# Stick-breaking stage of a two-stack transformer kernel: order of raw scores, running sums and compressed-block products

## The chip, the cores and the metric

The kernel runs on one core of one Trainium2 chip. The metric is the device time of one execution in microseconds, taken as the median over runs. Work is shared by five engines, each with a queue of its own that is worked in order: PE (TensorE, matrix products into PSUM), DVE (VectorE), ACT (ScalarE), POOL (GpSimd) and SP (SyncE, which issues transfers). The engines meet at semaphores only.

## The reference

Two transformer stacks follow each other on 512 tokens of width 1024. The second stack has two layers, and each of these mixes by four kinds of attention; the first kind, stick-breaking attention over four heads of 64, and the compression of blocks for the third kind are what the stage in question computes:

```python
def one_block(args):                       # stick_breaking_attention
    qb, i = args
    z = jnp.einsum('bhqd,bhkd->bhqk', qb, k).astype(jnp.float32) * scale
    mask = kpos[None, :] < qpos[:, None]
    log_keep = jnp.where(mask, -jax.nn.softplus(z), 0.0)
    suffix = lax.cumsum(log_keep, axis=3, reverse=True) - log_keep
    a = jnp.where(mask, jnp.exp(jax.nn.log_sigmoid(z) + suffix), 0.0)
    return jnp.einsum('bhqk,bhkd->bhqd', a.astype(v.dtype), v)

def compress(t, pos, w1, w2):              # nsa_attention
    blocks = t[:, cmp_idx] + pos
    return jax.nn.gelu(blocks.reshape(b, n_cmp, CMP_LEN * d) @ w1) @ w2
```

The weight of a key for a query is the sigmoid of its raw score times the product of (1 - sigmoid) over all keys between the two. In logarithms that is the raw score minus the sum of the softplus of all keys from this one up to the query.

## The kernel before, in words

`build` runs `first_stack` and then `second_stack`. A layer of the second stack is `project_stage_b` (products with the input weights), `stick_stage` (L2299), `attend_stage_b` (the other three attentions), `out_stage_b` and `mlp_stage_b`. Each stage is a block with one instruction list per engine, written out by hand, and the order in a list is the order of execution. Semaphores are wrapped in `Signal`; `x.at(layer, n)` is the value after n events of this layer.

**Units.** `STICK_UNITS` (L2296) is a list of eight units g = 0 to 7: two pairs of heads (`it` = 0, 1), and for each the four tiles of 128 keys, `st` = 3, 2, 1, 0, from the last keys to the first. A unit holds scores transposed, keys on partitions and queries on columns, for the queries from its own tile on: `width(g)` is 128, 256, 384 and 512 columns for each of two heads. So a unit of st = 3 has 256 columns in all, and one of st = 0 has 1024. The scores of unit g lie in PSUM in `pair(g)`, the two banks 2 (g mod 3) and the next, so three units are in flight. `term(st)` is the part of the tile `sb_softplus` where the softplus of unit st lies; the second pair of heads uses it again.

**What is done for each unit.** PE: `z_term(g)` (L2354) writes the raw scores. DVE: `bound_of(g)` (L2493) copies them with an upper bound into `sb_log`. ACT: `log_term(g)` (L2430) takes exp and ln(1 + x) of these. DVE: `softplus_of(g)` (L2502) takes the maximum of the raw score and that, and masks the diagonal 128 columns. PE: `logits(g)` (L2366) adds to the raw scores in PSUM minus the sums of softplus: `tri` for the own tile, `neg_ones` for later keys, and the causal mask. ACT: `weights(g)` (L2437) takes exp into `sb_weights`. PE: `mix(g)` (L2385) multiplies by v into bank 6.

**Running sums.** The `neg_ones` product of unit st reads only `term(st + 1)`. That is enough as POOL (L2592 to L2602) has by then added to it, in place, `term(st + 2)` from its second tile of 128 queries on, which holds the sum of all later ones. POOL does so for st = 1 and st = 0, after `logits(g - 1)`, which still reads the plain term.

**Order of the lists.** PE: z(0), z(1), the products of `compress(0, 0)` and `compress(0, 1)`, and then for each g logits(g), z(g + 2), mix(g - 1), with `fold(0)` at g = 1, `compress(1, .)` at g = 4 and 5 and `fold(1)` at g = 6. z(g) for g of 3 or more waits for weights(g - 3), whose PSUM pair it takes over. DVE: bound(0), bound(1), the block tensor `xb` of the keys (four additions, L2523), softplus(0), the same four for the values, and then bound(g + 1), softplus(g) for each g; from g = 4 on softplus(g) also waits for logits(3). ACT: for each g log_term(g), weights(g - 1), and at g = 1 and 6 `parts`, which copies the result of `compress` out of PSUM. Weights of `compress` come through the ring of two slots that SP fills (L2327); a slot is filled again when its product is done.

After the loop DVE computes the gelu of the compressed blocks and copies a few operands, PE makes the last two small products (L2421, L2424), and the stage ends. The tile `y_b` holds the outputs of the four attentions in eight parts: `Y_SB`, written here, and from `Y_MB` = 2 on parts that `attend_stage_b` writes.

Of the kernel before, what the change touches and what calls it, by code (L numbers as in the profile page):

```python
# [24 lines left out]
ALU = mybir.AluOpType  # L25
# [3 lines left out]
P = 128  # L29
# [2016 lines left out]
Y_SB, Y_MB, Y_NS, Y_DF = 0, 2, 4, 6  # L2046
# [252 lines left out]
def stick_stage(nc, S, ring, layer, A, M):  # L2299
# [4 lines left out]
    ps, w, mm_done, plain, v, col, y = S["psum"], ring["tiles"], ring["mm_done"], M["plain"], M["v"], M["col"], M["y"]  # L2304
# [5 lines left out]
    xb, hg, hgv, summed = M["xb"], M["hg"], M["hgv"], S["pool_side"]  # L2310
    cmp_placed, cleared, parts_out, folded = (
        S[x] for x in ("cmp_placed", "sb_cleared", "parts_out", "folded"))
    base, mm_base, U = 12, 50, len(STICK_UNITS)
# [4 lines left out]
    def pair(g):  # L2318
        return ps[:, 2 * (g % 3):2 * (g % 3) + 2, 0:width(g)]

    def term(st):
        return sp_[:, :, (TB * st - P * (st * (st - 1) // 2)):(TB * st - P * (st * (st - 1) // 2)) + TB - P * st]

    with nc.Block() as block:
# [6 lines left out]
        def _(pe):  # L2331
# [34 lines left out]
            def logits(g):  # L2366
                it, st = STICK_UNITS[g]
                n = width(g)

                pe.wait_ge(softplus.sem, softplus.at(layer, 2 * (g + 1)))  # L2370
                if st <= 1:

                    pe.wait_ge(summed.sem, summed.at(layer, 2 * it + 2 - st))
                pass_waits(pe, S)
                for hh in range(2):
                    out = ps[:, 2 * (g % 3) + hh, 0:n]
                    if st < 3:
                        nc.tensor.matmul(out[:, P:n], M["neg_ones"][:, :], term(st + 1)[:, hh, :],
                                         start=False, stop=False, skip_group_check=True)
                    nc.tensor.matmul(out[:, 0:P], ident_r, mask_r, start=False, stop=False, skip_group_check=True)  # L2380
                    mm = nc.tensor.matmul(out, M["tri"][:, :], term(st)[:, hh, :], start=False, stop=True,
                                          skip_group_check=True)
                mm.then_inc(logit.sem, 1)
# [15 lines left out]

            z_term(0)  # L2400
            z_term(1)
            compress(0, 0)
            compress(0, 1)
            for g in range(U + 1):
                if g < U:
                    logits(g)
                if 2 <= g + 2 < U:
                    z_term(g + 2)
                if g >= 1:
                    mix(g - 1)  # L2410
                if g == 1:
                    fold(0)
                if g in (4, 5):
                    compress(1, g - 4)
                if g == 6:
                    fold(1)
# [66 lines left out]
        def _(dve):  # L2483
# [31 lines left out]

            bound_of(0)
            bound_of(1)
            for kv in range(2):
                rows = slice(64 * kv, 64 * kv + 64)
                for t in range(2):  # L2520
                    for half in range(2):

                        last = nc.vector.tensor_tensor(  # L2523
                            xb[64 * t:64 * t + 64, kv, 8 * half:8 * half + 8, :],
                            tokens[rows, t, :, half:half + N_CMP],
                            pos[rows, t, 8 * half:8 * half + 8].unsqueeze(2).to_broadcast([64, 8, N_CMP]), ALU.add)
                last.then_inc(blocks_in.sem, 1)
                if kv == 0:
                    softplus_of(0)
            for g in range(1, U):  # L2530
                if g + 1 < U:
                    bound_of(g + 1)
                softplus_of(g)
                if g == 5:

                    dve.wait_ge(mixed.sem, mixed.at(layer, 4))
                    nc.vector.tensor_copy(y[:, Y_SB, :], ps[:, 6, :]).then_inc(stored.sem, 1)
# [54 lines left out]
        @block.gpsimd  # L2592
        def _(pool):

            for g, (it, st) in enumerate(STICK_UNITS):
                if st > 1:
                    continue

                pool.wait_ge(logit.sem, logit.at(layer, g))
                pass_waits(pool, S)  # L2600
                onto = term(st + 1)[:, :, P:]
                nc.gpsimd.tensor_tensor(onto, onto, term(st + 2), ALU.add).then_inc(summed.sem, 1)  # L2602


def attend_stage_b(nc, S, layer, M):
# [47 lines left out]
    with nc.Block() as block:  # L2653
# [197 lines left out]
        def _(act):  # L2851
# [59 lines left out]

            load_ln_and_exp(nc, act)

            act.wait_ge(cleared.sem, cleared.at(layer, 4 + 1))
            act.wait_ge(side_pe.sem, side_pe.at(layer, GATES_T))
            nc.scalar.activation(M["gate_rows"][0:12, :], ps[0:12, 4, :], ACT.Copy).then_inc(side_act.sem, 1)

# [30 lines left out]
        def _(dve):  # L2948
# [33 lines left out]
            def split_maxima(n):  # L2982
# [3 lines left out]
                if n:  # L2986

                    dve.wait_ge(turned.sem, turned.at(layer, n))
                else:

                    dve.wait_ge(cleared.sem, cleared.at(layer, 4 + 2))
                by_tile = top[:, :, 0:4].rearrange("p h i -> p i h")
                first = HALF_ROW if UNITS_B[n].get("half") else 0
                hi, lo = (top_turned[:, :, x:x + DH + 1:DH] for x in (first, first + 1))
# [181 lines left out]
def second_stack(nc, G, A, h_all, out):  # L3176

    h = h_all[:, :, META:TA]
    with ExitStack() as ctx:
# [5 lines left out]
        def signal(name, per_layer, step=1):  # L3185
            return Signal(sem(name), per_layer, step)
# [21 lines left out]
        for name, (a, b) in CONSTS_B.items():  # L3208
# [29 lines left out]
            sb_logit=signal("sb_logit", 8), sb_weight=signal("sb_weight", 8), sb_mixed=signal("sb_mixed", 8),  # L3238
            sb_stored=signal("sb_stored", 1), y_high=signal("y_high_b", len(LATE_Y)),
            side_pe=signal("side_pe", 8), side_act=signal("side_act", 9), side_dve=signal("side_dve", 21),  # L3240
            gate_pe=signal("gate_pe", 6), gate_out=signal("gate_out", 6), pool_side=signal("pool_side", 4 + 2))
        U = len(UNITS_B)
        for name, per in (("scored", U * STEPS_B), ("maxed", U * STEPS_B), ("joined", U), ("split_top", 2 * U), ("turned", U),
                          ("rows_out", U), ("score_t", U * STEPS_B), ("biased", U * STEPS_B), ("probs", U * STEPS_B),
# [314 lines left out]
```

## Time and profile before

| what | value |
|---|---|
| median of 3 runs | 3023.29 us (3022.91 to 3026.4) |
| profiled execution, its own time | 3026.57 us |
| its span, first to last instruction | 3024.8 us |
| mean granted clock of TensorE | 0.954 of 2.4 GHz |
| PE, DVE, ACT, POOL busy | 94%, 47%, 35%, 8% of the span |

The profile is that of one execution, and its durations are compared with its own time. A timeline has one row for instructions of one kind in succession on an engine, with the start in us from the span's start, the busy time, and in brackets the idle time ahead of it with what ended it. A product of fp32 operands shows as two matmul instructions, so a product for two heads is a row of four (x4). Busy times of neighbouring matmuls overlap by some hundredths of a microsecond, so start to start is the better measure of what one costs. PEclk in a row of windows is the granted clock as a share of 2.4 GHz.

### The profile page before, as it was taken

How to read it: one execution, taken by the hardware profiler on the slowest of the kernel's cores; microseconds unless marked ns; L12 is line 12 of the kernel's file. 1: busy time of each engine (PE TensorE's matmuls, PEld its weight loads, DVE VectorE, ACT ScalarE, POOL GpSimd, SP SyncE). 2: the span in 40 equal slices, each digit the busy share in tenths (PEclk: the TensorE clock that was granted, in tenths of full speed). 3: DMA queues.
4: the chain of work that ended last, by engine and by line, in shares of the span. 5: the costliest groups of instructions: out<-in, count | busy, mean ns of one | idle time of the engine just before them, and what ended most of it. 6: DMA issues, size and time to landing. Idle time of an engine off the chain costs nothing. (4 is left out here: it accounts for less than half of the span.)

```text
span 3024.8 us, 45263 instructions
## 1 busy us (share of the span) xinstructions
PE 2837.8 (94%) x17978; PEld 2415.0 (80%) x17978; DVE 1430.6 (47%) x2279; ACT 1062.9 (35%) x1478; POOL 244.5 (8%) x218
## 2 busy tenths in 40 slices
PE   7999899999999989999898889999989888999998
PEld 6986899998896889999786546788878654678886
DVE  3643577732673267772333654433333355443342
ACT  3244434322333443432323333423332333342232
POOL 1001200010100120001100022000010002200001
PEclk9989999999998999999999889999999988999999
DMA  3200322221220132222322001222222200122222
GB/s 122 98 29 29 119 97 83 88 94 69 89 84 1 57 119 89 91 89 87 125 94 84 29 1 56 84 97 98 97 94 100 84 29 1 47 82 96 97 97 111
DMA packets 44780, 236.98 MB, mean 78 GB/s; under 512 B 4894, under 2 KB 14750, under 8 KB 21872
## 3 DMA queue, kind: packets, MB, share of 16 engines
q1 hardware_dynamic: 34976, 222.09, 20.8%
q10 hardware_dynamic: 9680, 13.17, 1.3%
q8 instruction: 86, 1.41, 0.2%
q14 instruction: 38, 0.31, 0.0%
HBM read 233.09 MB, written 11.59 MB: 81 GB/s over the span
## 5 line engine op out<-in xcount | busy, mean ns | idle before, releaser
L161 PE MATMUL psum<-u_up_a_hi,w_a_hi 128*128 128x264 f32 x1408 | 378.5, 289 | 16.7 <-DVE u_up_a_lo L1883 15.6
L162 PE MATMUL psum<-u_up_a_lo,w_a_hi 128*128 128x264 f32 x1408 | 374.3, 286 | 0.0
L152 DVE TENSOR_TENSOR w_mlp_b_lo<-ring,w_mlp_b_hi 128x1024 fp32r<-128x1024 f32 x128 | 157.0, 1226 | 332.1 <-ACT w_mlp_b_hi L145 332.1
L152 DVE TENSOR_TENSOR w_a_lo<-ring,w_a_hi 128x1024 fp32r<-128x1024 f32 (+1 forms) x154 | 187.7, 1220 | 214.9 <-ACT w_a_hi L145 212.4
L164 PE MATMUL psum<-u_up_a_hi,w_a_lo 128*128 128x264 f32 x1408 | 287.1, 285 | 0.0
L161 PEld LDWEIGHTS psum<-u_up_a_hi,w_a_hi 128*128 128x128 f32 x1408 | 266.1, 189 | 23.5 <-issue 14.6
L145 ACT ACTIVATE w_a_hi<-ring 128x1024 fp32r<-128x1024 f32 (+1 forms) x154 | 161.4, 1049 | 299.2 <-PE psum L164 298.0
L162 PEld LDWEIGHTS psum<-u_up_a_lo,w_a_hi 128*128 128x128 f32 x1408 | 265.8, 189 | 0.5
L145 ACT ACTIVATE w_mlp_b_hi<-ring 128x1024 fp32r<-128x1024 f32 x128 | 135.6, 1060 | 302.6 <-PE psum L164 302.0
L164 PEld LDWEIGHTS psum<-u_up_a_hi,w_a_lo 128*128 128x128 f32 x1408 | 220.4, 190 | 0.0
L161 PE MATMUL psum<-u_up_b_hi,w_mlp_b_hi 128*128 128x512 f32 x512 | 201.5, 394 | 9.7 <-DVE u_up_b_lo L494 9.7
L162 PE MATMUL psum<-u_up_b_lo,w_mlp_b_hi 128*128 128x512 f32 x512 | 201.0, 393 | 0.0
L164 PE MATMUL psum<-u_up_b_hi,w_mlp_b_lo 128*128 128x512 f32 x512 | 200.9, 392 | 0.0
L161 PE MATMUL psum<-hid_b_hi,w_mlp_b_hi 128*128 128x512 f32 x512 | 199.3, 389 | 0.0
L164 PE MATMUL psum<-hid_b_hi,w_mlp_b_lo 128*128 128x512 f32 x512 | 199.2, 389 | 0.0
L162 PE MATMUL psum<-hid_b_lo,w_mlp_b_hi 128*128 128x512 f32 x512 | 199.2, 389 | 0.0
L161 PE MATMUL psum<-u_in_a_hi,w_a_hi 128*128 128x264 f32 x608 | 166.4, 293 | 23.6 <-DVE u_in_a_lo L1425 15.0
L162 PE MATMUL psum<-hid_a_lo,u_up_a_hi 128*128 128x264 f32 x660 | 173.9, 284 | 0.0
L161 PE MATMUL psum<-hid_a_hi,u_up_a_hi 128*128 128x264 f32 x660 | 173.3, 283 | 0.0
L162 PE MATMUL psum<-u_in_a_lo,w_a_hi 128*128 128x264 f32 x608 | 165.3, 291 | 0.0
L1857 DVE SCALAR_TENSOR_TENSOR y_a<-y_a,cols_a 128x528 f32<-128x528 f32 x176 | 135.4, 769 | 25.5 <-DVE y_a L1852 7.3
L161 PEld LDWEIGHTS psum<-u_in_a_hi,w_a_hi 128*128 128x128 f32 x608 | 118.3, 195 | 26.3 <-issue 23.3
(453 smaller groups left out, 6366.4 us busy)
## 6 DMA issues: line engine op xcount, KB each, us to landing
ring<-in_wup SPq DMA_DIRECT2D x44, 1024.0 KB, 4.8
ring<-in_wup_b SPq DMA_DIRECT2D x32, 1024.0 KB, 4.8
ring<-in_wdown_b SPq DMA_DIRECT2D x32, 1024.0 KB, 4.8
ring<-in_win SPq DMA_DIRECT2D x22, 1024.0 KB, 4.9
ring<-in_wdown SPq DMA_DIRECT2D x32, 704.0 KB, 4.0
ring<-in_win_b SPq DMA_DIRECT2D x12, 1024.0 KB, 4.8
near_copies<-near_rows ACTq DMA_DIRECT2D x2, 4608.0 KB
ring<-in_wout SPq DMA_DIRECT2D x8, 1024.0 KB, 4.9
```

The lines of the kernel that those rows point to most:

```text
L145: nc.scalar.activation(W["hi"][:, buf, 0:n], W["tiles"][:, slot, at:at + n], ACT.Copy).then_inc(W["w_hi"].sem, 1)
L152: nc.vector.tensor_tensor(W["lo"][:, buf, 0:n], W["tiles"][:, slot, at:at + n], W["hi"][:, buf, 0:n].bitcast(F32), ALU.subtract).then_inc( ...
L161: nc.tensor.matmul(out[c], a_hi, b_hi, start=start, stop=False)
L162: nc.tensor.matmul(out[c], a_hi, b_lo, start=False, stop=False)
L164: mm = nc.tensor.matmul(out[c], a_lo, b_hi, start=False, stop=stop)
L1857: nc.vector.scalar_tensor_tensor(out=cv[:, j, :], in0=z_pad[:, j, tap:tap + TA], scalar=wcol[tap], in1=cv[:, j, :], op0=ALU.mult, op1=ALU. ...
```

## The change

All of it is in `stick_stage`, but for the counts of one semaphore.

1. PE issues z(2) together with z(0) and z(1), and from then on z(g + 2) ahead of logits(g) and not behind it. The waits of z stay as they are.
2. The two `compress(0, .)` products follow logits(0); they stood ahead of it.
3. POOL writes the running sums to a place of their own, `earlier(st)`, two parts of `y_b` that are not in use yet (`Y_MB` and the next). The plain terms stay, so POOL waits for softplus(g - 1) and no longer for logits(g - 1). For st = 0 it makes two additions in place of one, the second behind a wait for the sum of st = 1.
4. logits(g) reads the next term's first tile from `term(st + 1)` and the rest from `earlier(st)`: where st is 1 or 0, two `neg_ones` products per head in place of one, over the same columns.
5. DVE's four additions for the values' block tensor follow softplus(3); they stood behind softplus(0).
6. POOL's semaphore counts six events a layer here and not four, so two later waits count from six.

```diff
@@ stick_stage
+    def earlier(st):
+
+        at = Y_MB + st
+        return y[:, at, :].rearrange("p (h c) -> p h c", h=2)[:, :, 0:P * (2 - st)]
...
@@ PE, logits(g)
                 if st <= 1:
 
-                    pe.wait_ge(summed.sem, summed.at(layer, 2 * it + 2 - st))
+                    pe.wait_ge(summed.sem, summed.at(layer, (3 * it + 1, 3 * it + 3)[1 - st]))
...
                     if st < 3:
-                        nc.tensor.matmul(out[:, P:n], M["neg_ones"][:, :], term(st + 1)[:, hh, :],
+                        nc.tensor.matmul(out[:, P:2 * P], M["neg_ones"][:, :], term(st + 1)[:, hh, 0:P],
+                                         start=False, stop=False, skip_group_check=True)
+                    if st < 2:
+                        nc.tensor.matmul(out[:, 2 * P:n], M["neg_ones"][:, :], earlier(st)[:, hh, :],
                                          start=False, stop=False, skip_group_check=True)
...
@@ PE, order
             z_term(0)
             z_term(1)
-            compress(0, 0)
-            compress(0, 1)
+            z_term(2)
             for g in range(U + 1):
+                if g >= 1 and g + 2 < U:
+                    z_term(g + 2)
                 if g < U:
                     logits(g)
-                if 2 <= g + 2 < U:
-                    z_term(g + 2)
+                if g == 0:
+                    compress(0, 0)
+                    compress(0, 1)
                 if g >= 1:
                     mix(g - 1)
...
@@ DVE, order
             bound_of(0)
             bound_of(1)
-            for kv in range(2):
+            def blocks(kv):
...
-                if kv == 0:
-                    softplus_of(0)
+
+            blocks(0)
+            softplus_of(0)
             for g in range(1, U):
                 if g + 1 < U:
                     bound_of(g + 1)
                 softplus_of(g)
+                if g == 3:
+                    blocks(1)
...
@@ POOL
-                pool.wait_ge(logit.sem, logit.at(layer, g))
+                pool.wait_ge(softplus.sem, softplus.at(layer, 2 * g))
                 pass_waits(pool, S)
-                onto = term(st + 1)[:, :, P:]
-                nc.gpsimd.tensor_tensor(onto, onto, term(st + 2), ALU.add).then_inc(summed.sem, 1)
+                onto = earlier(st)
+                if st == 1:
+                    nc.gpsimd.tensor_tensor(onto, term(2)[:, :, P:], term(3), ALU.add).then_inc(summed.sem, 1)
+                else:
+                    nc.gpsimd.tensor_tensor(onto[:, :, 0:P], term(1)[:, :, P:2 * P], term(2)[:, :, 0:P],
+                                            ALU.add).then_inc(summed.sem, 1)
+
+                    pool.wait_ge(summed.sem, summed.at(layer, 3 * it + 1))
+                    nc.gpsimd.tensor_tensor(onto[:, :, P:], term(1)[:, :, 2 * P:], earlier(1), ALU.add).then_inc(summed.sem, 1)
...
@@ attend_stage_b (and the same with + 2), second_stack
-            act.wait_ge(cleared.sem, cleared.at(layer, 4 + 1))
+            act.wait_ge(cleared.sem, cleared.at(layer, 6 + 1))
...
-            gate_pe=signal("gate_pe", 6), gate_out=signal("gate_out", 6), pool_side=signal("pool_side", 4 + 2))
+            gate_pe=signal("gate_pe", 6), gate_out=signal("gate_out", 6), pool_side=signal("pool_side", 6 + 2))
```

## Rows read from the trace of the kernel before

**Rows 1.** The page: busy time, share of the span and instructions of each engine
```profile
PE 2837.8 (94%) x17978; PEld 2415.0 (80%) x17978; DVE 1430.6 (47%) x2279; ACT 1062.9 (35%) x1478; POOL 244.5 (8%) x218
```

**Rows 2.** PE timeline, layer 0: start us, us, instructions [idle before, releaser]
```profile
1631.16 0.93 PE L2362 MATMUL psum<-plain 64*128 64x128 f32 x8 [1.00 <-PEq L2125]
1634.88 3.52 PE L2339 MATMUL psum<-ring,cmp_blocks 128*31 128x256 f32 x32 [2.79 <-DVE cmp_blocks L2523]
...
1642.58 0.77 PE L2378 MATMUL psum<-sb_softplus,consts 128*128 128x128 f32 x2 [2.41 <-DVE sb_softplus L2513]
...
1645.83 2.08 PE L2362 MATMUL psum<-plain 64*128 64x512 f32 x4
...
1650.73 0.67 PE L2378 MATMUL psum<-sb_softplus,consts 128*128 128x256 f32 x2 [1.53 <-DVE sb_softplus L2513]
...
1656.05 0.88 PE L2378 MATMUL psum<-sb_softplus,consts 128*128 128x384 f32 x2 [1.70 <-DVE sb_softplus L2513]
...
1661.90 0.30 PE L2380 MATMUL psum<-fixed_b 128*128 128x128 f32 x1 [0.95 <-DVE sb_softplus L2513]
...
1662.74 0.92 PE L2362 MATMUL psum<-plain 64*128 64x384 f32 x4
...
1665.93 0.46 PE L2378 MATMUL psum<-sb_softplus,consts 128*128 128x128 f32 x2 [0.27 <-DVE sb_softplus L2513]
...
1667.64 1.13 PE L2362 MATMUL psum<-plain 64*128 64x512 f32 x4
...
1669.06 1.07 PE L2339 MATMUL psum<-ring,cmp_blocks 128*31 128x256 f32 x16
1671.58 0.67 PE L2378 MATMUL psum<-sb_softplus,consts 128*128 128x256 f32 x2 [1.45 <-DVE sb_softplus L2513]
...
1674.12 0.65 PE L2396 MATMUL psum<-sb_weights,v_tm 128*64 128x256 f32 x4
...
1675.74 0.88 PE L2378 MATMUL psum<-sb_softplus,consts 128*128 128x384 f32 x2 [0.40 <-issue]
...
1679.14 0.87 PE L2396 MATMUL psum<-sb_weights,v_tm 128*64 128x384 f32 x4
1680.47 1.08 PE L2396 MATMUL psum<-sb_weights,v_tm 128*64 128x512 f32 x4 [0.47 <-ACT sb_weights L2443]
```

**Rows 3.** Windows: length, busy time and instructions by engine, PEclk, DMA share, GB/s
```profile
1642.50:1648.30 5.80, 5.72 (x18) 3.25 (x18) 0.26 (x1) 1.10 (x2) 0.72 (x1) 0.50 0.17 71
1650.00:1684.00 34.00, 26.61 (x144) 13.67 (x144) 17.70 (x41) 12.73 (x19) 3.26 (x3) 1.00 0.18 63
...
1690.00:1702.00 12.00, 10.98 (x72) 9.28 (x72) 6.78 (x24) 4.22 (x8) 0.00 (x0) 0.50 0.01 1
2444.00:2464.00 20.00, 18.98 (x128) 16.62 (x130) 10.62 (x38) 6.56 (x12) 0.32 (x1) 0.50 0.00 1
```

**Rows 4.** Timelines of DVE, ACT and POOL in the same stretch of layer 0
```profile
1635.32 0.42 DVE L2513 TENSOR_TENSOR sb_softplus<-sb_softplus,consts 128x256 f32<-128x256 f32 x1
1635.77 2.13 DVE L2523 TENSOR_TENSOR cmp_blocks<-plain,cols_b 64x248 f32<-64x248 f32 x4
...
1673.91 0.43 DVE L2513 TENSOR_TENSOR sb_softplus<-sb_softplus,consts 128x256 f32<-128x256 f32 x1
...
1653.44 0.81 ACT L2443 ACTIVATE sb_weights<-psum 128x768 f32<-128x768 f32 x1 [2.00 <-PE psum L2381]
...
1671.56 1.06 ACT L2435 ACTIVATE sb_log<-sb_log 128x1024 f32<-128x1024 f32 x1
...
1679.31 1.02 ACT L2443 ACTIVATE sb_weights<-psum 128x1024 f32<-128x1024 f32 x1 [2.19 <-PE psum L2381]
...
1653.53 1.27 POOL L2602 TENSOR_TENSOR sb_softplus<-sb_softplus 128x512 f32<-128x512 f32 x1 [6.72 <-PE psum L2381]
```

**Rows 5.** PE timeline, layer 1: first and last instruction of the walk
```profile
2388.62 0.93 PE L2362 MATMUL psum<-plain 64*128 64x128 f32 x8 [1.00 <-PEq L2125]
...
2439.61 1.08 PE L2396 MATMUL psum<-sb_weights,v_tm 128*64 128x512 f32 x4 [0.47 <-ACT sb_weights L2443]
```

More of the change, by code:

```diff
@@ L2989, in split_maxima @@
                 else:
-                    dve.wait_ge(cleared.sem, cleared.at(layer, 4 + 2))
+                    dve.wait_ge(cleared.sem, cleared.at(layer, 6 + 2))
                 by_tile = top[:, :, 0:4].rearrange("p h i -> p i h")
```

## The prediction

> **What bounds the kernel now.** The page first: the matmul engine is busy 94% of the span [rows 1], so time is won only where it idles or runs at its lower clock. The change touches one stage, stick_stage, which runs once in each of the two layers of the second stack. Its PE timeline in layer 0 [rows 2] is read next. From the first raw score (z_term(0), 1631.16) to the last product with v (mix(7), 1680.47) it takes 49.31 us, and the brackets show nine idle pieces: 2.79, 2.41, 1.53, 1.70, 0.95, 0.27, 1.45, 0.40 and 0.47, together 11.97 us. Six of them (2.41 to 1.45) stand in front of logits(g), and their releaser is the mask of the softplus on VectorE. The reason is a loop in the engine orders: PE issues z_term(g+2) only after logits(g), VectorE takes bound_of(g+2) before softplus_of(g+1), and logits(g+1) needs softplus(g+1). So a score that arrives late holds back a softplus whose own inputs were ready.
>
> The window view adds the clock [rows 3]: from 1642.5 to 1648.3 the granted clock is 0.50 (1.2 GHz), from 1650 to 1684 it is 1.00 (2.4 GHz), although PE is busy only 26.61 of 34 us there. At the low level logits(1) took 3.25 us (1642.58 to 1645.83) and z_term(3) 2.08; their twins logits(5) and z_term(7) took 1.71 (1665.93 to 1667.64) and 1.13. The 32 compress products took 3.52, twice 16 later ones at 1.07 make 2.14 [rows 2]. Low clock so costs 1.4 + 1.5 + 1.0 = 3.9 us in layer 0.
>
> Layer 1 is the same stage again, 2388.62 to 2439.61, or 50.99 us [rows 5], 1.7 longer.
>
> **The change, part by part.** Names: L is logits, z the raw scores, w the weights (exp on ScalarE), S the softplus with its mask.
>
> 1. **z(g+2) ahead of L(g).** Nothing is added, the loop above is cut. In its place PE waits in front of z(g+2) for w(g-1), which frees its PSUM pair, and L(g) is queued behind that wait. The new loop is L(g) → w(g) → z(g+3) → L(g+1), with mix(g-1) under w. From L's end to w's start passes 0.17 us (1679.14 to 1679.31, [rows 2, 4]) and from w's end to PE 0.14 (1680.33 to 1680.47). The waits left over, walking the eight units:
>  - before L(0): S(0) ends at 1635.74 on VectorE [rows 4], so L(0) starts at 1635.88. z(0), z(1), z(2) end at about 1632.9 (0.93 for two, and z(2) three quarters of z(7)'s 1.13). Idle 2.95. This is the old 2.79 with another name: compress, which stood there, now follows L(0).
>  - before z(3), L(1), z(4), L(2): none by the sum. L(0) and compress(0) end at 1640.3 (step 2), then z(3) 1.05 and L(1) 1.71 to 1643.05, mix(0) and fold(0) 0.9 more to 1643.95, and z(4) 0.4 to 1644.4, where L(2) may start. On the other side ScalarE copies the compress result (0.5 with its wait) before it may do the logarithm of unit 2 (twice 0.85, by columns from 1.06 at 1024), then S(2) takes 1.4 (0.95 by columns, mask 0.43) and its signal 0.14: 1644.2. This is the tightest place, slack 0.2 us. w(1) is done at 1643.8.
>  - before z(5): 0.17 + w(2) 0.81 + 0.14, less mix(1) 0.6 (mix(5)'s 0.65 less its overlap) [rows 2, 4]: 0.5.
>  - before z(6): 0.17 + 1.02 + 0.14 less mix(2) 0.8 (mix(6)'s 0.87 less its overlap): 0.5.
>  - before z(7): none, mix(3) and half of compress(1) lie there.
>  - before L(7): the copy behind compress(1), the logarithm and S(7) took from 1670.13 (1669.06 + 1.07) to 1674.34 (1673.91 + 0.43) [rows 2, 4], and 0.14 to PE makes 4.35. Meanwhile PE does L(6), 2.54 (1671.58 to 1674.12), then mix(5) and fold(1), together 1.2: 0.6 left.
>  - before mix(7): 0.5, as now.
>  Together 5.05, against 11.97: **6.9 us less idle time a layer.**
>
> 2. **Clock.** After its 2.95 us of idle PE begins low, as it does today after 2.79, so L(0) (+0.7) and part of compress (+0.7) are slow: the twin L(4) takes 0.84 at full clock (1661.90 to 1662.74) and compress 2.14, and the level rises again where it did today, some 3.5 us after work resumes; 1.4 instead of 3.9, **2.5 less**. That L(1) and z(3) then run at 1.00 I infer from [rows 3]: with 22% idle the level stayed full from 1650 on, and the new order leaves some 6% after L(0). But the level was low at L(1) in both layers, so I take a quarter of L(1)'s and z(3)'s 2.5 as lost all the same, 1.3 us over both layers. The Trainium skill, TensorE: Matmul & The Clock Gate, section What's actually happening, has the slow level as the default, released by activity, and says that the point of release varies between runs. By that rule alone a layer could lose the whole 2.5 by chance.
>
> 3. **The split ones-matmul.** L at st = 1 and 0 has one matmul more per head, the columns being the same. L(4) takes 0.84, L(5) 1.71, L(6) 2.54, L(7) 3.40 (1675.74 to 1679.14) [rows 2]. L(5) has one matmul more per head than L(4) and 256 columns more, and pays 0.87; L(6) and L(7) have 256 columns more each and pay 0.83 and 0.86. So a further matmul costs between 0 and 0.02; bounds 0 and 0.1. I take 0.02 for each of the eight a layer on PE's path: **0.2 us more.**
>
> 4. **POOL's sums.** Three instructions instead of two per half: one of 0.7 as before, and two of 0.7 (half the elements each) for the one of 1.27 [rows 4]. They start from S instead of from L. The first is ready 5 us before L(2) asks; the last pair begins at S(2), 1644.1, and ends at 1645.7, where L(3) comes at 1648.8 (1644.4 + L 2.5 + mix 0.6 + wait 0.5 + z 0.7); in the second half, walked the same way, 1662.9 against 1666.2. Slack 3 us, so nothing. They now run under VectorE instructions; today's runs from 1653.53 to 1654.80 beside one. If that cover went, L(3) and L(7) would each pay at most 1.5. The removed gain: only L(7) waits for POOL today, the 0.40 already counted.
>
> 5. **blocks(1) behind softplus(3).** About 2.1 us of VectorE, now under L(3) (3.4 us) [rows 4]. bound(5) starts 0.7 late, and its logarithm waits for w(3) some 3 us later in any case: nothing. The compress products moved behind L(0) cost no column. The ring's feed on SP is released some 2 us later at the first pair and earlier at the last; the next weights are wanted 17 us on: nothing. The wait counts 6+1 and 6+2 only renumber.
>
> **Sum.** Layer 0: 6.9 + 2.5 - 0.2 = 9.2. Layer 1 starts from a stage 1.7 longer with the same work, so 10.9. Both 20.1, less 1.3: 18.8 us. What follows the stage starts when mix(7) and the vector tail are done; that tail needs about 6 us from S(7) and ends just before mix(7)'s copy, so the whole is passed on. The profiled execution took 3026.57 us (span 3024.8), which gives 3007.8. The median shown is 3.3 lower, 3023.29, so 3004.5.
>
> **Rivals.**
>  - **B, the low clock comes back** at L(1) and z(3) in both layers: 20.1 - 5.0 = 15.1, or 3008. For it: in both layers the level fell after the first compress. Against: PE then sat idle for 2.41, which the new order removes. The next stage adds to the doubt: it runs at 0.50 for 20 us in layer 1 [rows 3], in layer 0 for 12, so its luck is worth up to half of 8, 4 us, either way.
>  - **C, the wait changes hands**: ScalarE's order puts log(g+1) ahead of w(g), so where log is late, z and L behind it are too. It decides as soon as log(g+1) ends after L(g). My walk has log(2) 0.5, log(3) 1.2 and log(7) 0.1 us ahead. If in six units w slipped by one 1.06 us half of a logarithm [rows 4], 6.4 us a layer come back: saved 20.1 - 12.8 = 7.3, or 3016. Against: bound and logarithm of a unit (3.3 at 1024 columns) are shorter than L beside them (3.4).
>  - **D, the change doesn't cut the loop**: PE reaches z(g+2) before w(g-1) and L(g) waits as long as before. 3023. Against: today's w starts 0.2 us after L ends, and the wait for S is longer than w in all wide units.
>  - **E, slower through the clock.** The stage now begins with matmuls between two waits. PE's work in it is 49.31 - 11.97 - 3.9 = 33.4 us at full clock, 31.6 without the three first z. If the level stayed at 0.50 throughout, that would grow by 0.9 of itself (3.25 for 1.71), 28 us instead of today's 3.9: 24 more against 6.9 won, 17 slower a layer, 3057. It decides from about 17 us of low level in the stage; today it is 9. Against: 34 us at 1.00 today with more gaps.
>
> **How the numbers follow.** My forecast 0.72, B 0.14, C 0.08, D 0.03, E 0.03. About 0.2%, 6 us, can be told from no change: my forecast, B and C are beyond it, D within, E slower. So faster 0.94, same 0.03, slower 0.03. Range: the best end has full clock at L(0) and compress too (2.8), nothing lost to chance (1.3) and the next stage at its better level (2 of the 4): 24 to 25 saved, 2999. The other end takes B, a matmul price of 0.1 (1.2 more), 2 us lost in the next stage and 1 us of signals left out: about 10.9 saved, 3012, rounded up to 3013. That leaves C, D and E out, 14 in 100.
>
> **What would show it.** In the timeline after: z(2) right behind z(1); L(0) near 4.7 us from the stage's start; compress after it; no softplus as releaser of PE but before L(0) and L(7), and ScalarE's weights before z(5), z(6) and mix(7), 0.5 each; POOL's sums ended 3 us before they are used; clock 1.00 from L(1) on; first z to mix(7) about 40 us in both layers. A stage of 43 us or more with 0.50 in it is B; with softplus or weights waits of over 1 us at four or more units, C; a stage unchanged in length, D.

## The result, and the profile after

The changed kernel takes 3012.99 us in the median of 9 runs (3006.82 to 3029.04). The kernel before, run beside it, takes 3025.96 (9 runs, 3016.39 to 3035.64). The ratio is 0.9958, 95% interval 0.9941 to 0.9975: 12.7 us less, between 7.6 and 17.9. The forecast was 18.8 us less, outside that interval. A second measurement of the same kernel (after_again, below) gave 0.9946 (0.9927 to 0.9965), 16.3 us less, between 10.6 and 22.1, and this interval holds the forecast. So the kernel is faster, as foreseen. Both measurements together put it at some 14 us less, give or take 4, and 18.8 lies at the edge of that.

The profiled execution took 3011.93 us with a span of 3010.2, against 3026.57 and 3024.8 before; the mean granted clock is 0.954 in both. The page's first row, as [rows 1] of before:
```profile
PE 2837.0 (94%) x18010; PEld 2418.0 (80%) x18010; DVE 1429.2 (47%) x2279; ACT 1061.7 (35%) x1478; POOL 244.9 (8%) x222
```
PE has 32 instructions more (the split ones-matmul), POOL 4, and the busy times are the same.

PE's timeline, layer 0, as [rows 2]. These are the first instructions, all five with idle time ahead of them, and the start of the next stage:
```profile
1637.49 1.57 PE L2367 MATMUL psum<-plain 64*128 64x128 f32 x12 [1.00 <-PEq L2125]
1642.21 0.30 PE L2388 MATMUL psum<-fixed_b 128*128 128x128 f32 x1 [3.15 <-DVE sb_softplus L2523]
...
1643.05 2.96 PE L2344 MATMUL psum<-ring,cmp_blocks 128*31 128x256 f32 x32
1645.94 1.74 PE L2367 MATMUL psum<-plain 64*128 64x512 f32 x4
...
1654.42 0.70 PE L2367 MATMUL psum<-plain 64*128 64x256 f32 x4 [0.47 <-ACT sb_weights L2453]
...
1659.84 0.92 PE L2367 MATMUL psum<-plain 64*128 64x384 f32 x4 [0.47 <-ACT sb_weights L2453]
...
1672.13 0.46 PE L2383 MATMUL psum<-sb_softplus,consts 128*128 128x128 f32 x2 [0.60 <-DVE sb_softplus L2523]
...
1675.55 0.87 PE L2404 MATMUL psum<-sb_weights,v_tm 128*64 128x384 f32 x4
1676.88 1.08 PE L2404 MATMUL psum<-sb_weights,v_tm 128*64 128x512 f32 x4 [0.47 <-ACT sb_weights L2453]
...
1680.66 0.60 PE L2814 MATMUL psum<-ident,gates 128*12 128x128 f32 x4 [1.66 <-PEq L2329]
```
The three first scores are one row of 12. From there to mix(7) it takes 39.39 us instead of 49.31. The idle pieces are 3.15, 0.47, 0.47, 0.60 and 0.47, in sum 5.16 instead of 11.97, and the softplus mask releases PE in two places only, L(0) and L(7).

POOL's sums, second half of layer 0:
```profile
1667.53 0.72 POOL L2618 TENSOR_TENSOR y_b<-sb_softplus 128x256 f32<-128x256 f32 x1 [3.75 <-DVE sb_softplus L2523]
1668.21 0.73 POOL L2622 TENSOR_TENSOR y_b<-sb_softplus,y_b 128x256 f32<-128x256 f32 x1
```
The last is done at 1668.94, 3.2 us before L(7) begins.

The window view: first z to mix(7), and then the first 25 us of the next stage, for layer 0 and for layer 1 (length, busy time and instructions of PE, PEld, DVE, ACT, POOL, PEclk, DMA share, GB/s):
```profile
1637.50:1676.90 39.40, 34.24 (x222) 19.20 (x222) 25.56 (x52) 19.65 (x32) 4.29 (x6) 0.96 0.29 107
1680.70:1705.70 25.00, 23.98 (x166) 19.45 (x166) 13.84 (x51) 8.25 (x14) 0.90 (x2) 0.59 0.01 2
2391.50:2429.30 37.80, 32.62 (x222) 18.76 (x222) 25.57 (x52) 19.68 (x32) 4.28 (x6) 1.00 0.30 112
2433.10:2458.10 25.00, 23.87 (x166) 18.94 (x166) 13.83 (x51) 8.31 (x14) 0.89 (x2) 0.61 0.00 1
```
and the same 25 us of the kernel before, which continue [rows 3]:
```profile
1684.20:1709.20 25.00, 23.36 (x180) 18.03 (x182) 15.85 (x56) 9.77 (x15) 0.98 (x2) 0.73 0.00 1
2443.40:2468.40 25.00, 23.98 (x166) 19.50 (x166) 13.82 (x51) 8.24 (x14) 0.92 (x2) 0.59 0.00 1
```
As the level is 0.50 or 1.00, the time at 0.50 in a window is 2 x (1 - PEclk) x its length. PEclk has two decimals, so such a time is good to a hundredth of the window's length: 0.4 us for a stage, 1.6 for 160 us. In the stage that is 3.2 us in layer 0 and none in layer 1. In the 25 us behind it, it is 20.5 and 19.5 (before: 13.5 and 20.5). PE does the same work there and is busy nearly all the time; at 0.50 it only gets through less of it (166 instructions, against 180).

**Where the time went.** From the first z to the start of the next stage, the two stages took 53.09 and 54.76 us before and take 43.17 and 41.53 now: 23.1 us saved. The span fell by 14.6. The other 8.5 lie in code that the change does not touch: layer 0's stage begins at 1637.49 instead of 1631.16 (6.3 later), the stretch between the two stages takes 6.5 us longer, and the rest after the second 4.3 less. The first of these is ahead of the changed code and can't be its doing; the second begins with the 25 us above. So 6.3 of the 8.5 us are the scatter of one execution. This one profile does not show what the change does behind its stage; the experiments below have to.

### The profile page after: what moved, and what is told of

The parts are those of the page before. It is cut to its first block and busy times, and to the rows that moved or that the text cites. A ratio compares the mean times of both kernels' runs of the same rounds, so it can differ in the third digit from the quotient of the medians.

```text
span 3010.2 us, 45331 instructions
## 1 busy us (share of the span) xinstructions
PE 2837.0 (94%) x18010; PEld 2418.0 (80%) x18010; DVE 1429.2 (47%) x2279; ACT 1061.7 (35%) x1478; POOL 244.9 (8%) x222
## 5 line engine op out<-in xcount | busy, mean ns | idle before, releaser
L161 PEld LDWEIGHTS psum<-u_up_a_hi,w_a_hi 128*128 128x128 f32 x1408 | 266.1, 189 | 23.9 <-issue 14.6
```

The costliest lines, as they stand in the source:

```text
L161: nc.tensor.matmul(out[c], a_hi, b_hi, start=start, stop=False)
```

## The experiments

All ratios are to the kernel before on the same chip. Two questions: which part gave the gain, and who took back a part of it. Theories: the forecast's own (the order of the scores is everything, the rest costs nothing and the stage's gain is passed on); that a moved part costs something; and that the clock behind the stage depends on the change.

### Parts alone

**scores_alone**: of the change, the order of the scores only.
```
             z_term(1)
+            z_term(2)
             compress(0, 0)
...
+                if g >= 1 and g + 2 < U:
+                    z_term(g + 2)
                 if g < U:
                     logits(g)
-                if 2 <= g + 2 < U:
-                    z_term(g + 2)
```


> The kernel before with z(2) issued with z(0) and z(1), and z(g+2) ahead of logits(g), and nothing else. Theory 1 (the order of the scores is the whole gain): first z to mix(7) takes 39 to 41 us in both layers, as in the changed kernel (39.4 and 37.8), and the time is 13 to 20 us below the kernel before; POOL's sum in place, after logits(2) and logits(6), ends at most 0.2 us before PE asks for it. Rival (the sums had to leave the path too): PE waits for POOL about 1 us before logits(3) and logits(7), so the stage is 41.5 us or more, and the gain half.

**sums_alone**: the kernel before with POOL's sums in their own place, started from the softplus, and the split ones-matmul.
```
-                pool.wait_ge(logit.sem, logit.at(layer, g))
+                pool.wait_ge(softplus.sem, softplus.at(layer, 2 * g))
...
-                onto = term(st + 1)[:, :, P:]
+                onto = earlier(st)
```


> The kernel before with only POOL's sums in a place of their own and the split ones-matmul. Theory 1: the 0.40 us in front of logits(7) goes, the split costs 0 to 0.2 us a layer; stage 49 to 51 us as before, time within 0.1% of before. Rival (the sums were half of the gain): stage 47 us or less.

**moves_alone**: the kernel before with compress(0) behind L(0) and blocks(1) behind softplus(3).
```
-            compress(0, 0)
-            compress(0, 1)
             for g in range(U + 1):
                 if g < U:
                     logits(g)
+                if g == 0:
+                    compress(0, 0)
+                    compress(0, 1)
```


> The kernel before with only the compress products behind logits(0) and the values' blocks behind softplus(3). Theory 1: z(2) still follows logits(0) and compress, no loop is cut; logits(0) starts 1 to 1.5 us earlier, z(2) no earlier as compress now stands between; stage 49 to 52 us, time within 0.15% of before, rather slower. Rival (the moves bring some of the gain): stage 47 us or less.

**sums_in_place**: the changed kernel with the sums where they were.
```
-                pool.wait_ge(softplus.sem, softplus.at(layer, 2 * g))
+                pool.wait_ge(logit.sem, logit.at(layer, g))
...
-                onto = earlier(st)
+                onto = term(st + 1)[:, :, P:]
```


> The changed kernel with POOL's sums put back in place, behind logits(g-1), one ones-matmul per head again. Theory 1: POOL has 1.75 us between the end of logits(2) and the start of logits(3), and 1.8 before logits(7), and needs 0.17 + 1.27 + 0.14 = 1.6; so the stage stays within 0.3 us of the changed kernel's 39.4 and 37.8 at equal clock, and the time within 0.1%. Rival: PE waits for POOL before logits(3) or logits(7) by 0.5 us or more, stage 40.5 us or more at full clock.

Measured: scores_alone 0.9904 (0.988 to 0.9927), sums_alone 0.9983 (0.9964 to 1.0003), moves_alone 1.0019 (0.9998 to 1.004), sums_in_place 0.993 (0.9908 to 0.9953). The order of the scores alone gives 29 us, twice what the whole change gives and more than the 13 to 20 us expected. sums_in_place is 0.3% faster than the changed kernel where 0.1% at most was expected, though the two intervals overlap. The sums' new place gives nothing that can be told from none; the moves give nothing, or cost.

What the sums' place is worth inside the stage is read from the wait before L(7), in sums_in_place and then in scores_alone:
```profile
1663.11 0.89 PE L2383 MATMUL psum<-sb_softplus,consts 128*128 128x384 f32 x2 [0.74 <-DVE sb_softplus L2520]
```
```profile
1663.01 0.88 PE L2383 MATMUL psum<-sb_softplus,consts 128*128 128x384 f32 x2 [0.74 <-DVE sb_softplus L2519]
```
0.74 with the sums in place, 0.60 in the changed kernel: 0.14 us a layer. The releaser is the softplus in both. What differs is its last instruction, the mask, which took 0.55 us in sums_in_place, where POOL's addition ran at the same time, and 0.42 in the changed kernel, where POOL was done by then:
```profile
1662.41 0.55 DVE L2520 TENSOR_TENSOR sb_softplus<-sb_softplus,consts 128x256 f32<-128x256 f32 x1
1661.41 1.27 POOL L2612 TENSOR_TENSOR sb_softplus<-sb_softplus 128x512 f32<-128x512 f32 x1 [3.23 <-PE psum L2386]
```
```profile
1671.56 0.42 DVE L2523 TENSOR_TENSOR sb_softplus<-sb_softplus,consts 128x256 f32<-128x256 f32 x1
```
So the sums in place don't hold PE up themselves here; they slow the mask.

The moves, in the PE timeline of moves_alone:
```profile
1637.40 0.45 PE L2380 MATMUL psum<-fixed_b 128*128 128x128 f32 x1 [3.79 <-DVE sb_softplus L2514]
...
1638.95 3.64 PE L2339 MATMUL psum<-ring,cmp_blocks 128*31 128x256 f32 x32
1642.52 1.38 PE L2362 MATMUL psum<-plain 64*128 64x384 f32 x4
...
1646.19 0.46 PE L2378 MATMUL psum<-sb_softplus,consts 128*128 128x128 f32 x2 [2.29 <-DVE sb_softplus L2514]
```
With only two scores ahead, PE waits 3.79 instead of 2.79 at the start, and 2.29 instead of 2.41 before L(1). The loop was not cut, so the moves only bring the compress products later. The first stage even takes 54.0 us, 2 more than the longest expected, as it runs longer at 0.50.

The stage is as long in scores_alone as in the changed kernel, but what follows is not. scores_alone, stage and the 25 us behind it, layer 0, then those of layer 1:
```profile
1628.60:1667.70 39.10, 34.27 (x204) 18.32 (x204) 26.22 (x52) 19.57 (x32) 4.10 (x4) 0.96 0.30 108
1671.50:1696.50 25.00, 23.26 (x184) 17.15 (x184) 16.73 (x60) 9.74 (x15) 0.95 (x2) 0.80 0.00 1
2415.70:2440.70 25.00, 23.19 (x184) 17.10 (x184) 16.73 (x60) 9.74 (x15) 0.94 (x2) 0.80 0.00 1
```
10 us at 0.50 behind each stage, against 20.5 and 19.5. This is where the two kernels part, so the next runs asked whether it repeats and what sets it.

### Again, and further changes of the order

**after_again** and **scores_alone_2** are the changed kernel and scores_alone once more, unaltered.

> The changed kernel once more, unaltered. Theory 1 (the stage gained about 20 us, and what differed in the first measurement was low-clock time elsewhere, by chance): ratio to before 0.9925 to 0.9965, and the span outside the two stages is 2804 us plus 0.47 of the low-clock time there, within 1.5 us. Theory 2 (the changed stage leads the next stage into a longer low stretch, each time): 24 us or more of low clock in the 40 us behind each of the two stages, and the ratio stays at 0.9958 or above.

> Only the order of the scores changed, once more, beside the changed kernel on one chip. Theory 1: within 0.15% of the changed kernel, since its stage is as long (39.1 against 39.4 and 37.8) and the rest is the same code; 10 us of low clock behind the stages was chance, so 10 to 26 now. Theory 3 (the moves and the new place of the sums cost something): again 0.3% or more below the changed kernel, with shorter low stretches behind both stages.

**further**: the changed kernel with blocks(0) behind softplus(1), compress(0) behind L(1), fold(0) and parts(0) at g = 2, and parts(1), ScalarE's copy behind compress(1), ahead of weights(6).
```
-                if g == 0:
+                if g == 1:
                     compress(0, 0)
                     compress(0, 1)
...
-            blocks(0)
             softplus_of(0)
...
+                if g == 1:
+                    blocks(0)
```


> The changed kernel with the keys' block additions behind softplus(1), the first two compress products and their copy one unit later, and the second copy behind the logarithm of unit 7. Theory 1: logits(0) at 4.0 instead of 4.7 us, logits(2) 2 us earlier, the 0.6 us before logits(7) gone: stage 36 to 38 us, 3 to 6 us off the time of the changed kernel. Rival: the work moved meets the next unit (compress then stands before z(4)), stage as long as now.

**end_only**: the changed kernel with only the early parts(1) of it; on ScalarE, parts is the copy of the compress result.
```
+                if g == 7:
+                    parts(1)
                 weights(g - 1)
...
-                if g in (1, 6):
-                    parts(g // 6)
+                if g == 1:
+                    parts(0)
```


> The changed kernel with only the second copy out of PSUM moved behind the logarithm of unit 7 on ScalarE. Theory 1: logits(7) no longer waits for softplus(7), 0.6 us a layer shorter (38.8 at equal clock), time within 0.1%. Rival: fold(1) or the gelu chain behind the copy becomes late, and the stage's end moves out.

**compress_first**: the changed kernel with compress(0) back ahead of the loop.
```
             z_term(2)
+            compress(0, 0)
+            compress(0, 1)
...
-                if g == 0:
-                    compress(0, 0)
-                    compress(0, 1)
```


> The changed kernel with the two compress products ahead of logits(0) again; all else as changed. Theory A (where compress stands decides how the clock runs in the stage and behind it, the sums and the blocks decide nothing): like scores_alone, ratio 0.988 to 0.993, stage 39 us with 3.4 us of low clock in it, and the two following stages with 90 us of low clock or less in their first 160 us, both layers together (changed kernel 112 and 119, scores_alone 82 and 89). Theory B (the new place of the sums or of the blocks makes the difference): like the changed kernel, ratio 0.9946 or above and 105 us or more of low clock there.

**scores_end**: scores_alone with the edit of end_only.

> Only the order of the scores changed, and the second copy out of PSUM behind the logarithm of unit 7 on ScalarE. Theory A: stage 38.4 us (0.7 less than scores_alone), the low clock behind the stage moves with the new end and may be longer or shorter; ratio 0.988 to 0.993. Rival: the end of the stage is set by the vector tail, stage no shorter.

Measured: after_again 0.9946 (0.9927 to 0.9965), scores_alone_2 0.9916 (0.9889 to 0.9943), further 0.9912 (0.9885 to 0.994), end_only 0.9934 (0.9911 to 0.9956), compress_first 0.9909 (0.9877 to 0.9941), scores_end 0.9911 (0.988 to 0.9942). Both repeats fall inside the intervals of the first measurements: scores_alone does better than the changed kernel, though on one chip their intervals overlap. Parts(1) ahead of the weights takes the wait before L(7) away in end_only and further. In scores_end the stage gets only 0.16 us shorter, since now POOL's sum in place is what L(7) waits for, 0.57 us. So the sums' new place is worth something only once that other wait is gone.

The profiles add a pattern in when the level falls behind the stage. In the changed kernel it falls within 1 us of the next stage's start in both layers of both profiles. after_again, the 25 us behind the stages of layers 0 and 1:
```profile
1680.10:1705.10 25.00, 23.96 (x166) 19.46 (x166) 13.74 (x51) 8.28 (x14) 0.96 (x2) 0.59 0.00 1
2435.80:2460.80 25.00, 23.83 (x166) 19.01 (x166) 13.77 (x51) 8.32 (x14) 0.96 (x2) 0.61 0.00 1
```
It does so in both layers of sums_in_place too (0.6 us behind the start in each) and in moves_alone (0.8 and 1.2). In scores_alone, its repeat and scores_end it falls 5.4 to 5.8 us behind the start, 6 times in 6. compress_first has one of each, 5.6 in layer 0 and -0.8 in layer 1:
```profile
1674.50:1699.50 25.00, 23.13 (x184) 17.22 (x184) 16.74 (x60) 9.69 (x15) 0.90 (x2) 0.80 0.00 1
2424.90:2449.90 25.00, 23.87 (x166) 18.99 (x166) 13.80 (x51) 8.32 (x14) 0.92 (x2) 0.61 0.01 1
```
One of each is also what the kernel before has (5.4, then 0.6), and sums_alone and further. In end_only the level is low for some 3 us at the start, returns, and falls again 6.6 and 6.9 us behind it. The early fall is followed by 17 to 20.5 us at 0.50, the late one by 10 to 14. So the pattern goes with the place of the compress products, but not in every stage, and compress_first's 99 us at 0.50 behind both stages lie between what its two theories expected (90 or less, 105 or more), while its time is that of scores_alone.

### Filling PE's idle time

These add products that compute nothing that is used: their target in PSUM is overwritten by the next product that uses it. Their only purpose is what they do to the clock.

**fill** has three of them (two matmul instructions each) behind z(2) in the changed kernel, in the wait before L(0), and **scores_fill** two in scores_alone, ahead of compress(0).
```
             z_term(2)
+            for _ in range(3):
+                nc.tensor.matmul(ps[:, 6, :], M["tri"][:, :], plain[:, 0, :], start=True, stop=True)
```


> The changed kernel with three products of 512 columns more on PE, into a bank not in use, in its 3 us of idle time ahead of logits(0); they compute nothing that is used. Theory A: no low clock in the stage in any layer, stage 37.8 us, as in the one stage of the changed kernel that had none; what stands behind the stage then still begins badly (20 us of low clock), so the ratio is 0.001 below the changed kernel's only. Rival: the level falls all the same, stage 39.4 or, if the filling delays logits(0), more.

> Only the order of the scores changed, and two products of 512 columns more on PE in its 2 us of idle time ahead of compress; they compute nothing that is used. Theory A: the level does not fall in the stage, compress takes 2.1 us in place of 3.5, stage 37.5 us; if the fall merely comes later, behind the stage, the ratio stays at 0.990 to 0.993. Rival: filling does not hold the level, stage 39 us.

**fill_end** has two at the end of the changed kernel's stage, **fill_end_long** four, and **fill_both** has those of fill and of fill_end.
```
             mm.then_inc(projected.sem, 1)
+            for _ in range(2):
+                nc.tensor.matmul(ps[:, 5, :], M["tri"][:, :], plain[:, 0, :], start=True, stop=True)
```


> The changed kernel with two products of 512 columns more on PE at the end of the stage, under the last copies of the other engines; they compute nothing that is used. Theory A (the level falls at the border of the stages because PE has little to do there): it falls 3 us or more into the next stage instead of within 1 us of its start, the low stretch there is 10 to 14 us and not 20.5, ratio 0.989 to 0.993. Rival (chance): as the changed kernel, 0.9946 to 0.9958.

> The same with four such products, so that the stage ends 1.7 us later than in the changed kernel. Theory A: stage to next stage 1.7 us longer in each layer, but still no slower than the changed kernel, as the low stretch behind is shorter by 7 to 10 us in each. Rival: 3 to 4 us slower than the changed kernel.

> The changed kernel with three products more ahead of logits(0) and two more at the end of the stage. Theory A: no low clock in the stage (37.8 us) and 10 to 14 us at the start of the next; ratio 0.987 to 0.991. Rival: as fill, 0.9894, or worse since the end was good there without filling.

Measured: fill 0.9894 (0.986 to 0.9927), scores_fill 0.994 (0.9916 to 0.9964), fill_end 0.9911 (0.9881 to 0.9941), fill_end_long 0.9912 (0.988 to 0.9943), fill_both 0.9886 (0.9858 to 0.9915). fill does better than expected: its stages are 37.8 us long, as foreseen, but behind them the level is low for 13.5 us of the first 25 and not for 20, and the ratio is 0.005 below the changed kernel's and not 0.001.

**scores_fill** is scores_alone with a shorter stage, and its ratio is higher (0.994 against 0.9904 and 0.9916), though the intervals overlap. Stage and next 25 us of its layer 0:
```profile
1631.40:1669.90 38.50, 34.63 (x210) 18.33 (x211) 26.63 (x52) 19.71 (x32) 4.11 (x4) 1.00 0.29 110
1673.60:1698.60 25.00, 23.83 (x166) 19.02 (x166) 13.75 (x51) 8.31 (x14) 0.97 (x2) 0.60 0.00 1
```
The filler keeps the stage at 1.00, and then the level is gone at the start of the next one, 20 us of it where scores_alone has 10.

**fill_end** and **fill_end_long** make the stage longer. The end of layer 0's stage in fill_end:
```profile
1675.37 1.94 PE L2438 MATMUL psum<-plain,consts 128*128 128x512 f32 x4
1677.60 0.60 PE L2816 MATMUL psum<-ident,gates 128*12 128x128 f32 x4 [0.30 <-PEq L2329]
```
PE's idle time at the border is 0.30 us where it was 1.66. The 25 us behind it, layers 0 and 1:
```profile
1677.60:1702.60 25.00, 23.42 (x190) 17.24 (x192) 16.73 (x60) 9.95 (x16) 0.94 (x2) 0.80 0.01 2
2423.00:2448.00 25.00, 23.23 (x184) 17.16 (x184) 16.74 (x60) 9.77 (x15) 0.98 (x2) 0.80 0.00 1
```
10 us at 0.50 in each, and the fall comes 7.1 and 5.7 us behind the start. fill_end_long holds PE for 3.65 us, and the row of layer 1 stays at 1.00 all through:
```profile
1678.02 3.65 PE L2438 MATMUL psum<-plain,consts 128*128 128x512 f32 x8
```
```profile
1682.00:1707.00 25.00, 23.42 (x180) 18.17 (x182) 15.88 (x56) 9.70 (x15) 0.91 (x2) 0.73 0.01 2
2434.00:2459.00 25.00, 21.55 (x214) 15.69 (x214) 18.71 (x68) 11.26 (x18) 1.21 (x3) 1.00 0.01 1
```
From the first z to the next stage it takes 46.41 and 45.27 us, 2.1 and 2.2 longer than after_again, and yet it is faster than after_again by 0.0034. The two intervals overlap from 0.9927 to 0.9943, so this one pair alone would not decide. fill_end says the same, and so do the rows: the two kernels with filler at the end stand together at 0.991, give or take 0.0025, and the changed kernel's two measurements at 0.9953, give or take 0.0013.

**fill_both** is the fastest, 2995.53 us (6 runs) beside 3029.55 of the kernel before, and beats both kernels. Its layer 0:
```profile
1635.56 2.84 PE L2412 MATMUL psum<-plain,consts 128*128 128x512 f32 x6
1638.80 0.30 PE L2388 MATMUL psum<-fixed_b 128*128 128x128 f32 x1 [0.40 <-DVE sb_softplus L2527]
...
1639.64 1.93 PE L2344 MATMUL psum<-ring,cmp_blocks 128*31 128x256 f32 x32
```
```profile
1634.10:1671.80 37.70, 35.33 (x226) 19.71 (x226) 25.52 (x52) 19.63 (x32) 4.30 (x6) 1.00 0.30 112
1676.00:1701.00 25.00, 23.40 (x190) 17.22 (x190) 16.74 (x60) 9.95 (x16) 0.96 (x2) 0.80 0.01 2
```
The filler behind z(2) took nothing from L(0), which still waits for softplus, and compress takes 1.93 instead of 2.96.

### All of it in one table

For each profile: both stages, first z to mix(7); time at 0.50 in the first 160 us behind each stage, both layers together; what these two would save; and what the runs gave. The third column is worked out: what the stages up to the start of the next one save against 107.8 us before, plus 0.47 times what the second column is below 102. The 0.47 is fitted: over the profiles without filler at the end, the span outside the two stages is 2805 us plus 0.47 times its time at 0.50, within 1.6 us. The rule was found after the first runs, and the later ones agree with it. The second column is good to 2 us.

| kernel | stages, us | us at 0.50 behind | would save, us | measured, us |
|---|---|---|---|---|
| before | 49.3, 51.0 | 102 | | |
| moves_alone | 54.0, 51.1 | 109 | -8 | -6 |
| sums_alone | 48.8, 52.9 | 93 | 3 | 5 |
| after | 39.4, 37.8 | 112 | 18 | 13 |
| after_again | 40.5, 39.3 | 118 | 13 | 16 |
| scores_fill | 38.4, 38.4 | 125 | 13 | 18 |
| end_only | 38.5, 38.6 | 102 | 23 | 20 |
| sums_in_place | 40.8, 40.9 | 106 | 17 | 21 |
| scores_alone_2 | 39.1, 39.1 | 90 | 27 | 25 |
| further | 39.3, 36.5 | 109 | 21 | 27 |
| scores_end | 39.0, 38.9 | 90 | 28 | 27 |
| fill_end | 40.7, 39.4 | 90 | 25 | 27 |
| fill_end_long | 40.5, 39.4 | 83 | 25 | 27 |
| compress_first | 39.1, 39.0 | 99 | 24 | 28 |
| scores_alone | 39.1, 39.1 | 83 | 31 | 29 |
| fill | 37.8, 37.8 | 96 | 27 | 32 |
| fill_both | 37.8, 38.0 | 80 | 34 | 34 |

Every kernel with the new order of the scores has stages of 36.5 to 40.9 us; their measured gains go from 13 to 34 us, and it is mostly the column of the clock behind the stage that sorts them (over these 14 rows its correlation with the measured gain is -0.78, that of the stages' length -0.28). The measured numbers carry some 6 to 10 us of uncertainty either way, and single profiles are one execution each: the two of the changed kernel would save 18 and 13 where the runs gave 13 and 16.

## Why the prediction was right or wrong

- **Idle time (step 1): right.** 5.16 us where 5.05 was forecast, and each piece where it was put: 3.15 (2.95) before L(0), 0.47 twice (0.5) before z(5) and z(6), 0.60 (0.6) before L(7), 0.47 before mix(7). L(0) starts 4.72 us from the stage's start. scores_alone shows that the cut loop is the source of it: it has the short stage without any of the rest. C did not occur, nor did D.
- **Clock in the stage (step 2): right in size, not in place.** Four stages of the changed kernel (39.4, 37.8, 40.5, 39.3) have 3.2, 0, 6.5 and 3.1 us at 0.50; their mean of 39.2 us stands against the forecast's 40 and 50.2 before. The step put the low level at L(0) and the first part of compress. In the profile after, layer 0, L(0) took 0.84 us (1642.21 to 1643.05), as at full clock, and the low level lay in compress and z(3). They took 2.96 and 1.74 us, against 1.93 and 1.13 in layer 1, where the level did not fall: 1.6 us lost, where the step had 1.4. (Its 2.14 for compress at full clock adds two rows that each overlap their neighbour, and is 0.2 too long.) B, the low level at L(1) and z(3) too, came in part: z(3) was slow in two of the four stages, L(1) in none. E did not occur.
- **Split matmul (step 3): right.** L(6) and L(7) take 2.61 (1667.71 to 1670.32) and 3.42 (1672.13 to 1675.55), against 2.54 and 3.40.
- **POOL's sums (step 4): right.** Done 3.2 us ahead of L(7). What they gain, 0.40 was counted, is 0.14 a layer by sums_in_place, and nothing in the time.
- **"What follows the stage starts when mix(7) and the vector tail are done ... so the whole is passed on": here it failed.** The first half is right: the next stage starts 3.78 us after mix(7) begins, before and after, and in the profile the gain up to that start was 23.1 us, 3 more than the 20.1 summed. But the sum put what the next stage makes of it at nothing, and left it to chance ("its luck is worth up to half of 8, 4 us, either way"). In four stages of four the changed kernel lost the level within 1 us of the border; the kernel before did so in one of two. Over 160 us behind each stage, both layers together, 10 to 16 us more at 0.50 than before, times 0.47, are 5 to 8 us. With 20 to 23 us saved up to the border that leaves 13 to 18, where 13 and 16 were measured. That this next stage can be worth more than the shortfall is shown by experiment: fill_end and fill_end_long add matmul work at the border and nothing else, the level then holds 5 to 7 us into the next stage or through its first 25 us, and they are faster although their stages are longer. How large the loss is against the kernel before rests on one profile of it.
- **Step 5, "The compress products moved behind L(0) cost no column": true of columns, and no ground for calling the move free.** With it (changed) and without it (compress_first) the ratio is 0.9946 to 0.9958 and 0.9909, with stages of the same length within a microsecond or two. sums_in_place and scores_alone point the same way (0.993 and 0.9904), but their intervals overlap, and they differ in the place of the values' block additions as well. By what way a move at the start of the stage shifts the fall 40 us later stays open: one of compress_first's two stages still fell early.
- **The range's upper end** had 2 us for the next stage, and C, D and E outside. The median of the 9 runs lies at that end. Up to 8 us of next stage on the losing side would have been the honest bound, as layer 1 before stood at 20.5 us of low level there and nothing said that layer 0 would not join it.

## What to carry to other kernels

Where PE bounds, a shorter stage is worth what the stage behind it makes of it: read the granted clock on both sides of the border and price what the next stage costs at the other level. Issue a product whose inputs are ready ahead of one that waits, and add moves that only seem free one at a time, each with its own measurement. Where PE must idle just ahead of a stretch that runs at the low level, a few products more in the gap can pay for themselves, as in fill and fill_end; they need not, as scores_fill shows, so this too is measured each time.

## What was not expected of the hardware

- PE can be busy nearly all the time and its clock still be low. In the 25 us behind the stage of layer 0 PE was busy for 23.98 us at a mean of 0.59 in the changed kernel, and for 23.26 us at 0.80 in scores_alone. The instructions are the same; one execution stayed at 0.50 for 20 us of them and the other for 10. The Trainium skill, TensorE: Matmul & The Clock Gate, section What's actually happening, has activity release the throttle. fill_end and fill_end_long agree with that: more matmul work at the border, and 10 us or none at 0.50 in three of four windows of 25 us, 13.5 in the fourth. In scores_fill more work at the stage's start kept the level at 1.00 through the stage, and it then fell 0.6 us before the next one.
- A stage made shorter did not make the kernel faster (scores_fill against scores_alone), and one made longer did (fill_end_long against the changed kernel).
- VectorE's mask took 0.55 us while POOL's addition ran, and 0.42 when it didn't (sums_in_place and the changed kernel).
- Runs of one kernel on one core lie up to 9 us below and 14 above their median (after_again: 3002.57 to 3025.10), and in the profiles the difference is time at the low level: two spans of the changed kernel, 3010.2 and 3018.7, have mean clocks of 0.954 and 0.951.
